# The 256-token upward projections of a float32 transformer kernel: high and low activations side by side in one 512-wide product, and the gate by tangent

**Trace summary.** The page is one execution under the profiler, slowest core; times in us unless marked ns, Lnnn a source line. Parts: engine busy times, 40 slices in busy tenths (PEclk is TensorE's granted clock), DMA queues, the critical chain, the costliest instruction groups (busy, mean ns, idle before and its releaser), DMA issues.

```text
span 1616.2 us, 23438 instructions
## 1 busy us (share of the span) xinstructions
PE 1566.8 (97%) x9152; PEld 1281.7 (79%) x9152; DVE 1029.8 (64%) x1577; ACT 794.6 (49%) x1338; POOL 113.5 (7%) x130
## 2 busy tenths in 40 slices
PE   6999999999999999998999999999999999999999
PEld 2864688778888887477998777779998787699987
DVE  3637755455466447466875566868885658788863
ACT  3536735343355325654764456654544466544542
POOL 0111000010000001001000030100000111000000
PEclk8999999999999999999999999999999999999999
DMA  9538623577478324676997698346665695356653
GB/s 349 155 94 299 220 84 103 165 260 242 147 256 277 120 78 143 209 247 216 334 313 257 207 304 287 120 119 183 184 185 191 202 325 191 94 155 183 183 186 113
DMA packets 201005, 322.41 MB, mean 199 GB/s; under 512 B 14576, under 2 KB 100864, under 8 KB 200768
## 3 DMA queue, kind: packets, MB, share of 16 engines
q1 hardware_dynamic: 192992, 293.51, 56.6%
q0 software_dynamic: 7680, 27.34, 4.7%
q10 hardware_dynamic: 224, 0.07, 0.0%
HBM read 298.27 MB, written 22.61 MB: 199 GB/s over the span
## 4 chain that ended last, share of the span: by engine, by line
PE 90%; DVE 4%; DMA 2%; ACT 2%; issue 1%; POOL 0%; SPq 0%; POOLq 0%; DVEq 0%; ACTq 0%
PE bank L2192 55%; PE pair_bank L2192 21%; PE bank L2261 3%; PE pair_bank L2476 1%; PE bank L2507 1%; PE bank L2487 1%; PE pair_bank L2527 1%; DMA raw<-in_w_in 1%; DVE w_lo L1553 1%; PE bank L2417 1%; PE bank L2787 1%; DMA raw<-in_w_ada 1%; PE bank L2287 1%; PE bank L2397 1%; DMA raw<-in_w_mlp 1%
## 5 line engine op out<-in xcount | busy, mean ns | idle before, releaser
L1553 DVE TENSOR_TENSOR w_lo<-raw,w_hi 128x1024 fp32r<-128x1024 f32 (+2 forms) x374 | 447.9, 1219 | 272.6 <-ACT w_hi L1150 270.8
L1150 ACT CAST w_hi<-raw 128x1024 fp32r<-128x1024 f32 (+1 forms) x416 | 427.9, 1044 | 366.9 <-PE bank L2192 249.0
L2192 PE MATMUL pair_bank<-act_hi,w_hi 128*128 128x256 f32 (+1 forms) x744 | 230.1, 309 | 5.9 <-DVE act_lo L1666 3.1
L2192 PE MATMUL pair_bank<-act_hi,w_lo 128*128 128x256 f32 (+1 forms) x744 | 227.7, 306 | 0.0
L2192 PE MATMUL pair_bank<-act_lo,w_hi 128*128 128x256 f32 (+1 forms) x744 | 227.6, 306 | 0.0
L2192 PE MATMUL bank<-w_hi,hid_hi 128*128 128x512 f32 x560 | 222.1, 397 | 0.0
L2192 PE MATMUL bank<-w_hi,hid_lo 128*128 128x512 f32 x560 | 221.6, 396 | 0.0
L2192 PE MATMUL bank<-w_lo,hid_hi 128*128 128x512 f32 x560 | 221.6, 396 | 0.0
L2192 PE MATMUL bank<-w_hi,act_hi 128*128 128x512 f32 (+2 forms) x528 | 205.9, 390 | 8.0 <-DVE w_lo L1553 3.9
L2192 PE MATMUL bank<-w_hi,act_lo 128*128 128x512 f32 (+2 forms) x528 | 199.5, 378 | 0.0
L2192 PE MATMUL bank<-w_lo,act_hi 128*128 128x512 f32 (+2 forms) x528 | 199.3, 377 | 0.0
(11 more groups left out here) (244 smaller groups left out, 2101.8 us busy)
## 6 DMA issues: line engine op xcount, KB each, us to landing
raw<-in_w_mlp SPq DMA_DIRECT2D x128, 512.0 KB, 4.4
raw<-in_w_in SPq DMA_DIRECT2D x112, 512.0 KB, 4.4
raw<-in_w_ada SPq DMA_DIRECT2D x96, 512.0 KB, 5.7
raw<-in_w_gate SPq DMA_DIRECT2D x44, 512.0 KB, 3.7
raw<-in_w_up SPq DMA_DIRECT2D x44, 512.0 KB, 3.8
raw<-in_w_down SPq DMA_DIRECT2D x44, 512.0 KB, 3.5
split_lo<-w_lo POOLq DMA_DIRECT2D x36, 512.0 KB, 4.0
w_lo<-split_lo SPq DMA_DIRECT2D x36, 512.0 KB, 5.2
```

The costliest lines, as they stand in the source:

```text
L1150: nc.scalar.copy(hi_of(i)[:, 0:w], raw[:, i % RAW, 0:w]).then_inc(hi_ready, 1)
L1553: nc.vector.tensor_tensor(w_lo[:, i % RAW, 0:w], raw[:, i % RAW, 0:w], hi_of(i)[:, 0:w].bitcast(F32), ALU.subtract).then_inc(lo_ready, 1)
L2192: ins = nc.tensor.matmul(o, a[x], b[y], start=first and i == 0, stop=True, skip_group_check=True)
```

**Old kernel.**

| What | Before |
|---|---|
| Median of 3 runs | 1617.65 us |
| Span of the profiled execution | 1616.2 us |
| TensorE matmul busy | 1566.8 us (97%) |
| VectorE busy | 1029.8 us (64%) |
| ScalarE busy | 794.6 us (49%) |
| DMA, mean over the span | 199 GB/s |
| TensorE's share of the chain that ended last | 90% |
| Upward product, first block, layer 1 | 738 to 838 us |
| Upward products, second block | 1083 to 1210 us and 1425 to 1551 us |

**Computes.**

```python
# first block; layer 1 has x alone (256 tokens), w1: 1024 x 4096
def squared_relu_mlp(h, w1, w2):
    return jnp.square(jax.nn.relu(h @ w1)) @ w2
...
# second block, both layers (256 tokens), w_gate and w_up: 1024 x 2816
h2 = rms_norm_2(x, ffn_norm_g[l])
x = x + (jax.nn.silu(h2 @ w_gate[l]) * (h2 @ w_up[l])) @ w_down[l]
```

**Modification.** The high and low activations become two halves of one tensor. In the three upward stages with 256 tokens, each group of three 256-wide matmuls becomes one 512-wide matmul (high weights by high and low activations side by side, into two halves of a bank) and one 256-wide matmul (low weights by high activations, into the second half). The two halves are summed on the way out: ScalarE copies the second half to SBUF, VectorE adds the first. A tile of 128 rows now takes a whole bank, so in the first block one bank holds half a step, and in the second the gate and the up product take a pair of banks each. The squaring in the first block and the gate's arithmetic in the second move between the engines; the gate is computed with tanh, and the reciprocal goes.

```diff
+            def beside(self, o, hi, lo, k, first):
+                nc.tensor.matmul(tiles(o, 2), hi, act[:, :, k, NT:2 * NT], start=first, stop=True, skip_group_check=True)
+                return nc.tensor.matmul(o[:, NT:2 * NT], lo, act_hi[:, k, NT:2 * NT], start=False, stop=True, skip_group_check=True)
...
-        act_hi = sb("act_hi", [P, KT, 2 * NT], F32R)
-        act_lo = sb("act_lo", [P, KT, 2 * NT], F32R)
+        act = sb("act", [P, 2, KT, 2 * NT], F32R)
+        act_hi, act_lo = act[:, 0], act[:, 1]
...
+        pairs = [top.enter_context(nc.psum_tensor(f"pair_bank{i}", [P, 2, 512], F32)) for i in range(4)]
+        pair_bank = pairs[0]
+        bank = [p[:, i, :] for p in pairs for i in range(2)]
...
+        def up2_banks(j, which):
+            return pairs[((0, 3), (1, 2))[j % 2][which]]
...
# ScalarE, first block, layer 1
+                def drain_sides(j):
+                    if j >= 2:
+                        e.wait_ge(hidden, n.at("hidden", (l, h, j - 2)))
+                    for f in range(2):
+                        self.full(("up1", l, h, 2 * j + f))
+                        nc.scalar.copy(fa1[:, j % 2, f * NT:(f + 1) * NT], up1_bank(l, h, 2 * j + f)[:, NT:2 * NT]).then_inc(low_out, 1)
...
+                    e.wait_ge(hidden_wide, n.at("hidden_wide", (l, h, j)))
+                    nc.scalar.copy(hid1_hi[:, j * 512:(j + 1) * 512], fa1[:, j % 2, :]).then_inc(squared, 1)
...
# VectorE, first block, layer 1
+                def sides(j):
+                    for f in range(2):
+                        t = fa1[:, j % 2, f * NT:(f + 1) * NT]
+                        e.wait_ge(low_out, n.at("low_out", (l, h, 2 * j + f)))
+                        nc.vector.tensor_tensor(t, up1_bank(l, h, 2 * j + f)[:, 0:NT], t, ALU.add).then_inc(summed, 1)
...
+                    t = fa1[:, j % 2, :]
+                    nc.vector.scalar_tensor_tensor(t, t, 0.0, t, ALU.max, ALU.mult).then_inc(hidden_wide, 1)
...
+                    e.wait_ge(squared, n.at("squared", (l, h, j)))
+                    nc.vector.tensor_tensor(hid1_lo[:, j * 512:(j + 1) * 512], t, hid1_hi[:, j * 512:(j + 1) * 512].bitcast(F32),
+                                            ALU.subtract).then_inc(hidden, 1)
...
# ScalarE, second block
-                            self.order(nc.scalar.activation(fa2[:, j % 2, :], gb[:], ACT.Exp, scale=-1.0))
-                            nc.scalar.add(fa2[:, j % 2, :], fa2[:, j % 2, :], 1.0).then_inc(gate_exp, 1)
+                            nc.scalar.copy(tiles(fa2[:, j % 2, :], 2), up2_banks(j, 0)[:, :, NT:2 * NT]).then_inc(low_out, 1)
+                            e.wait_ge(summed, n.at("summed", ("gate", l, j)))
+                            nc.scalar.activation(fb2[:, j % 2, :], fa2[:, j % 2, :], ACT.Tanh, scale=0.5).then_inc(gate_tanh, 1)
...
+                    e.wait_ge(multiplied, n.at("multiplied", ("up2", l, j, 1)))
+                    nc.scalar.copy(tiles(fc2[:], 2), up2_banks(j, 1)[:, :, NT:2 * NT]).then_inc(low_out, 1)
...
# VectorE, second block
+                        if q == 2:
+                            e.wait_ge(low_out, n.at("low_out", ("gate", l, j)))
+                            nc.vector.tensor_tensor(tiles(g, 2), up2_banks(j, 0)[:, :, 0:NT], tiles(g, 2), ALU.add).then_inc(summed, 1)
                         self.step()
                         if q == 2:
-                            e.wait_ge(gate_exp, n.at("gate_exp", (l, j)))
-                            self.order(nc.vector.reciprocal(ex, ex))
-                            nc.vector.tensor_tensor(ex, gb[:], ex, ALU.mult).then_inc(drained_g, 1)
...
+                            e.wait_ge(gate_tanh, n.at("gate_tanh", (l, j)))
+                            self.order(nc.vector.scalar_tensor_tensor(g, f, 1.0, g, ALU.add, ALU.mult))
-                    nc.vector.tensor_tensor(f, ub[:], ex, ALU.mult).then_inc(gated, 1)
+                    e.wait_ge(low_out, n.at("low_out", ("up", l, j)))
+                    nc.vector.tensor_tensor(tiles(fc2[:], 2), up2_banks(j, 1)[:, :, 0:NT], tiles(fc2[:], 2), ALU.add).then_inc(summed, 1)
+                    e.wait_ge(summed, n.now["summed"])
+                    nc.vector.scalar_tensor_tensor(f, g, 0.5, fc2[:], ALU.mult, ALU.mult).then_inc(gated, 1)
...
# TensorE: waits for a bank, and the products
+                                if l:
+                                    e.wait_ge(summed, n.at("summed", (l, h, idx - 3)))
...
+                                if l:
+                                    ins = self.beside(o, hi, lo, k, k == 0)
...
+                            e.wait_ge(summed, n.at("summed", (("gate", "up")[which], l, j - 2)))
...
-                                    ins = self.three(b[:, f * NT:(f + 1) * NT], [v[:, kk, f * P:(f + 1) * P] for v in w],
-                                                     [a[:, k, NT:2 * NT] for a in (act_hi, act_lo)], k == 0 and f == 0)
+                                    ins = self.beside(b[:, f, :], *(v[:, kk, f * P:(f + 1) * P] for v in w), k, k == 0)
```

More of the change, by code:

```diff
@@ L206, in build @@
                 fb2 = sb("fb2", [P, 2, 2 * NT], F32, s2)
+                fc2 = sb("fc2", [P, 2 * NT], F32, s2)
                 xn_beside = sb("xn_beside", [P, TT, D], F32, s2)
@@ L209, in build @@
                 xn2 = sb("xn2", [P, TT, D], F32, s2)
-        pair_bank = top.enter_context(nc.psum_tensor("pair_bank", [P, 2, 512], F32))
-        bank = [pair_bank[:, i, :] for i in range(2)]
-        bank += [top.enter_context(nc.psum_tensor(f"bank{i}", [P, 512], F32)) for i in range(2, 8)]
+        pairs = [top.enter_context(nc.psum_tensor(f"pair_bank{i}", [P, 2, 512], F32)) for i in range(4)]
+        pair_bank = pairs[0]
+        bank = [p[:, i, :] for p in pairs for i in range(2)]
         split_lo = nc.dram_tensor("split_lo", (len(EARLY), P, 1024), F32).ap()
@@ L280, in build @@
         hidden = sem("hidden")
-        gate_exp = sem("gate_exp")
+        low_out = sem("low_out")
+        summed = sem("summed")
+        hidden_wide = sem("hidden_wide")
+        gate_tanh = sem("gate_tanh")
         gated = sem("gated")
-        drained_g = sem("drained_g")
         gate_hi = sem("gate_hi")
@@ L556, in turned_bank @@
         def turned_bank(m, t, a):
-            return bank[a if t == 0 else 7 if a else 6 if m % 2 else 2]
+            if m % 2:
+                return bank[6 * a + t]
+            return bank[a if t == 0 else 7 if a else 2]
+        def up2_banks(j, which):
+            return pairs[((0, 3), (1, 2))[j % 2][which]]
         STREAMWISE = (1, 2)
@@ L1461, in drain @@
                     n.put("squared", (l, h, f))
+                def drain_sides(j):
[4 more added lines that the diff above has]
+                        nc.scalar.copy(fa1[:, j % 2, f * NT:(f + 1) * NT], up1_bank(l, h, 2 * j + f)[:, NT:2 * NT]).then_inc(low_out, 1)
+                        n.put("low_out", (l, h, 2 * j + f))
+                    e.wait_ge(hidden_wide, n.at("hidden_wide", (l, h, j)))
+                    nc.scalar.copy(hid1_hi[:, j * 512:(j + 1) * 512], fa1[:, j % 2, :]).then_inc(squared, 1)
+                    n.put("squared", (l, h, j))
                 for j in range(FF1 // 256 // HALVES[l]):
@@ L1465, in up1 @@
                         self.extras("mlp1", l, 32 * h + 2 * j + q)
-                    for f in (2 * j, 2 * j + 1) if l == 0 else (j,):
-                        drain(f)
+                    if l:
+                        drain_sides(j)
+                    else:
+                        drain(2 * j)
+                        drain(2 * j + 1)
             def rows2(self, l):
@@ L1527, in up2 @@
                 for j in range(FF2 // 256):
-                    gb = bank[(0, 2)[j % 2]]
                     for q in range(4):
@@ L1534, in up2 @@
                             e.wait_ge(multiplied, n.at("multiplied", ("up2", l, j, 0)))
-                            self.order(nc.scalar.activation(fa2[:, j % 2, :], gb[:], ACT.Exp, scale=-1.0))
-                            nc.scalar.add(fa2[:, j % 2, :], fa2[:, j % 2, :], 1.0).then_inc(gate_exp, 1)
-                            n.put("gate_exp", (l, j))
+                            nc.scalar.copy(tiles(fa2[:, j % 2, :], 2), up2_banks(j, 0)[:, :, NT:2 * NT]).then_inc(low_out, 1)
+                            n.put("low_out", ("gate", l, j))
+                            e.wait_ge(summed, n.at("summed", ("gate", l, j)))
+                            nc.scalar.activation(fb2[:, j % 2, :], fa2[:, j % 2, :], ACT.Tanh, scale=0.5).then_inc(gate_tanh, 1)
+                            n.put("gate_tanh", (l, j))
+                    e.wait_ge(multiplied, n.at("multiplied", ("up2", l, j, 1)))
+                    nc.scalar.copy(tiles(fc2[:], 2), up2_banks(j, 1)[:, :, NT:2 * NT]).then_inc(low_out, 1)
+                    n.put("low_out", ("up", l, j))
                     e.wait_ge(gated, n.at("gated", (l, j)))
@@ L2094, in low @@
                     n.put("hidden", (l, h, f))
+                def sides(j):
```

(61 more changed lines are left out.)

**Effect.** Slower: a run takes 0.83% more time than it did.

The changed kernel takes 1631.56 us (median of 5 runs, 1627.64 to 1633.99), the kernel before 1617.65: a ratio of 1.0083, 95% interval 1.007 to 1.0097. It is 13.9 us slower where 8.7 us less were forecast, and lies outside the forecast range. The profiled execution has a span of 1629.7 us, 13.5 more than before.

The account below looks back on a forecast made before the run. TensorE was taken to set the pace in all three stages. From 1617.65 us, 8.7 less for the second block's gated stages and 0 for the first block's layer 1 gave about 1609 us, range 1604.5 to 1614.

Parts of the forecast that it names:

- I expect this stage to gain nothing, between 3 gained and 4 lost.: Layer 1 of the first block: 256 triples offer 3.2 us, but VectorE comes to 10.7 of 11.1 us, so no gain.
- So I expect nearly all of the 8.7 us: Second block's gated stages: 704 triples each lose one matmul start of about 12 ns, 8.7 us in all, with VectorE relieved.
- the pair of one wide and one narrow matmul: Changed upward products on TensorE: 0.3462 us for the pair against 0.3585 for three narrow matmuls.
- The wide price, 0.2267 us: Time of one 512-wide matmul, taken from layer 0's upward product as 10.88/48 us.
- If the 512-wide read of two separate halves runs slower than a plain one: 1625 us: All 960 wide matmuls: 20 ns more each would turn the gain into a 7 us loss; chance of slower 0.09.

**Why the prediction was wrong.**

**The main cause.** In layer 1 of the first block the change halves what a bank holds but leaves three banks. The two halves of a step are worked on in turn, so by the program the bank of the first half is full at three quarters of its step and wanted back at one quarter of the next: half a step, 2.8 us. Before, a bank was wanted back two steps, 11.5 us, after it was full. What empties a bank stands in its engines' programs behind the work on weights still to come: ScalarE's copy behind its casts, and now VectorE's sum, which frees the bank, behind its splits (the subtractions that make the low parts of the weights). TensorE so waited 16.5 us for sums, 9.4 us of that between 762 and 793 us, where a slot of weights came late from DMA, as it had before, at the price then of a wait of 0.7 us. With six half-step banks and nothing else changed the kernel took 1619.25 us in place of 1631.56: 12.3 of the 19.6 us that the stage costs. That VectorE and no longer ScalarE frees the bank made up about 0.9 of the 6.10 us of the longest wait, by the trace; no run changes it alone.

**The second cause, hidden behind the first.** ScalarE wrote the high part of the hidden layer ahead of its next casts, and this waits for VectorE's square, which waits for the sums behind the splits, which wait for the casts: a closed loop of 5.4 to 6.5 us a turn, 6.19 on the mean with six banks, where TensorE needs 16 pairs of 0.347 us, 5.55 us. Moving the high part behind the next casts brings 1.6 us with three banks (1629.92 us, within the noise) and 1619.25 - 1610.91 = 8.3 with six. With three banks TensorE's wait for the bank hides the loop: from the sixth to the last of 16 steps a step took 6.49 us in the changed kernel, 6.29 with the loop alone opened, 6.19 with the banks alone doubled and 5.48 with both. So the gains do not add: 12.3 alone and 1.6 alone, 20.7 together.

**"I expect this stage to gain nothing, between 3 gained and 4 lost."** This step failed: the stage lost 18.5 us by the trace (101.7 to 120.2 us). The prediction counted VectorE's work per two steps, 10.7 of 11.1 us, saw that it fits, and took the new waits and "only half a step of spare banks" for a margin of a few us. The sum of the work was about right: with six banks and the later high part VectorE is busy 29.88 of 32 us, and TensorE all 32. In the changed kernel VectorE was busy 25.73 of 32, and still TensorE stood and waited for its sums. What had to be read was not the load but the order: who frees the bank, what stands in front of that in the engines' programs, and for how long the banks cover its latest arrival. The trace before showed how late that can be: a 6.99 us wait of VectorE for a cast, more than twice the 2.8 us that were spare. With VectorE's low-part subtraction left out, 1.4 us less per step, the kernel took 1632.13 us: with three banks, work taken off VectorE buys nothing.

**"So I expect nearly all of the 8.7 us" in the gated stages.** The mechanism held, the size did not: with these stages alone changed the kernel took 1611.97 us against 1617.62, a gain of 5.6. TensorE stays full (123.70 of 123.70 us) and VectorE falls from 110 to 88 us, as foreseen. The term that was mis-sized is the pair of one wide and one narrow matmul: 123.76 / 352 = 0.3516 us, not 0.3462. Three narrow ones took 126.41 / 352 = 0.3591. So a merge saves 7.5 ns, not 12. The wide price, 0.2267 us, was taken from another stage, layer 0's upward product; here the next matmul began 0.2349 us after a wide one, on the mean of the first gated stage. Why is not settled: in two runs a later gated stage with the same instructions came to 122.29 / 352 = 0.3474 us a pair, which saves 11.7 ns.

**"If the 512-wide read of two separate halves runs slower than a plain one: 1625 us".** The forecast time of this rival came near by chance. The read costs at most 5 ns a pair (0.3522 against 0.3474 us with a contiguous read, 1609.66 us in all), not 20, and in two runs one whole stage with two halves ran at 122.3 us like the contiguous one. The loss came from somewhere else.

**In layer 1 no gain of the new product itself is shown.** With six banks and the later high part the kernel took 1610.91 us, with the old layer 1 1611.97; their intervals against the kernel before (0.9947 to 0.9973, and 0.9953 to 0.9978) overlap. The stage took 99.4 us with the new product, and with the old one 101.7, 100.1 and 99.5 us in three traces.

**What to carry to other kernels.**

When a change makes a tile fill a bank that two tiles shared, count the cover not in banks but in time, from a bank being full to its being wanted back, and compare it with the longest wait of the instructions that empty the bank, everything ahead of them in their engines' programs included. Here VectorE at 93% of the time was harmless, and at 80% it held TensorE up: look for rings in which engines that work through their programs in order each hold the other's next instruction behind a result. When opening one ring brings little, open the others with it before it is called harmless.

**What the runs showed of the hardware that was not expected.**

During the wait of 6.10 us TensorE's granted clock fell: it was 1.00 from 768 to 770 us and 0.50 from 772.70 to 775.60, the lower level of 1.2 GHz. The next pairs began 0.64 us apart (773.51, 774.15, 774.79 us), against 0.35 at 2.4 GHz a few us later, and the 16 products of line 2311 took 2.83 us, before 1.92. An estimate from these rows: about 2.4 us on top of the wait, 1.4 for the first four pairs (2.86 us for 4 x 0.353) and 0.9 for the 16 products.

A pair of one wide and one narrow matmul ran at two paces at a granted clock of 1.00: 0.350 to 0.354 us in the steps of most gated stages and 0.347 in those of others. In the two runs with the later high part, with three banks and with six, the first gated stage took 123.8 us and the second, with the same instructions, 122.3 us; the contiguous read stayed at 122.3 in both stages. Which of the operands' places, the other engines' traffic or something else decides was not tried.

Matmuls of this float format in a stream began further apart than their columns at 2.4 GHz account for. A 512-wide one began every 226.7 ns in layer 0 (10.88 us for 48), 13.4 ns above 512 / 2.4 GHz = 213.3 ns. The Trainium skill, "TensorE: Matmul & The Clock Gate", section "Back-to-back issue gap", has N / 2.4 + 2.5 ns as the gap of an isolated matmul, with N the columns. The stream in this trace has 13.4 ns in place of the 2.5, and for it the measurement decides.
